# The 32 sample tokens move from the last token group to the second, in a streamed GLA / differential attention / expert-lookup layer

## The chip, the cores and the metric

The kernel runs on one core of a Trainium2 chip. The metric is the device time of one execution in microseconds, as the median of several runs. The core has five engines that run their own instruction streams in order and meet at semaphores: TensorE (PE in the profile, its weight loads PEld), VectorE (DVE), ScalarE (ACT), GpSimd (POOL) and SyncE (SP), which here only issues DMA transfers.

## The reference

One transformer layer is applied to 1024 prompt tokens and to 32 sample tokens (the sample has a cache of 512 past keys and values and its own recurrent state). All weights are shared.

```python
h = modulate(x, norm1_gain, sh1, sc1)           # sh, sc, gt from w_mod; prompt and sample differ
gq, gk, gv, gr, glr, dq, dk, dv, gates = split(h @ w_in)
o_a, gla_state = gla_recurrence(q, k, v, log_a, gla_h0)   # prompt: h0 = 0; sample: h0 = state_gla
y_a = (rmsnorm(o_a, gla_gain) * silu(gr)) @ w_gla_out
o_b = softmax(q1 k1) v - lam * softmax(q2 k2) v           # prompt: mask by chunks of 64; sample: past + own keys
y_b = (rmsnorm(o_b, diff_gain) * (1 - lambda_init)) @ w_diff_out
x = x + gt1 * ((sigmoid(g_a) * y_a + sigmoid(g_b) * y_b) @ w_out)
h2 = modulate(x, norm2_gain, sh2, sc2)
idx, g = top 16 of 128 x 128 product keys, for each of 8 heads      # 128 rows a token
x = x + gt2 * sum over the 128 rows of  g * gelu(h2 . peer_u[idx]) * peer_v[idx]
```

The outputs are x for prompt and sample, the new keys and values, and the two final recurrent states.

## The kernel before, in words

Tokens are cut into tiles: 0 to 7 are the prompt's, 128 tokens each; tile 8 is the sample, 32 tokens. The dense part of the layer (the trunk: projections, recurrence, attention, merge, output projection, product keys) is run in five groups of tiles, `GROUPS` (L33): tile 0; 1 and 2; 3 and 4; 5 and 6; 7 and the sample. Every group reads all weights again, in loads of 1 MB through three buffers (`load_weights`, L1703, issued by SP in the order of `weight_order`, L105). Some loads are used with the tokens as the stationary side of the matmul (`tokens`, L608, matmul on L614: one pass of 256 columns for each tile, however many tokens it has), the others with the tokens streaming (`channels`, L619, matmul on L625: as many columns as the group has tokens). The recurrence goes through a group's tiles one after another with a state held in SBUF, the sample after the prompt. In the last group `store_state` (L1813) writes the prompt's state out, waits for it, and loads the sample's state in its place; `store_state2` (L1825) writes the sample's out. Both stand on SP's queue.

Attention (`attend_plan`, L208) goes through the heads and the tiles of a group in ticks; a tile of over 512 keys needs two parts of transposes and applications, and so two ticks, and its scores fill both halves of the PSUM pair, so that the next tile's scores wait (`wide`, L774). Keys and values of a group are loaded once a head for the largest prompt tile, and once more for the sample (`kv_loads`, L87).

The expert lookup is the larger part of the traffic. A unit (`UNITS`, L47) is 32 tokens with 128 rows each: 32 gathers of 128 rows of 8 KB, 1 MB a gather, issued by GpSimd (L1698) into a ring of nine slots. Two gathers make one step: VectorE takes the two dot products with the token (`dots`, L1644), ScalarE the gelu (L1199), VectorE scales two diagonals (L1655), TensorE adds the weighted rows (L876) and so frees the slots. A unit has 16 steps; there are 33 units, 528 steps: four units for each prompt tile and one, the last, for the sample. Which 128 rows a token takes is chosen by VectorE (`select`, 48 pieces for a tile, of which 30 go beside the product keys for the first tile of a group).

Both parts are interleaved by a planner in Python, `sequence()` (L275), the same order for every engine. First the trunk of tile 0 runs alone, with the selection of its rows and fourteen ticks of the next group's trunk (`EARLY`, L52). After that the 528 steps run in order, and between them the ticks of the trunks of groups 1 to 4, spread evenly by a cost that each tick is given. The trunk of group g must end a number of steps before the first step of its own tiles: 16 for group 1 (`LEAD_1`), 24 for the others (`LEAD`, L51); the last 18 pieces of the selection of its first tile lie in that lead, the selection of a second tile beside the units of the first:

```python
first = [NB * min(u for u in range(NU) if UNITS[u][1] in tiles) for tiles in GROUPS]
ends = [0] + [first[g] - (LEAD if g > 1 else LEAD_1) for g in range(1, NG)]
```

So `first` is 0, 64, 192, 320, 448 and `ends` 0, 48, 168, 296, 424: group 1's trunk is spread over 48 steps, group 2's over 120, those of groups 3 and 4 over 128 each, and the last 104 steps have no trunk beside them.

## Time and profile before

| | before |
|---|---|
| median of 3 runs | 4312.25 us (4308.04 to 4312.65) |
| the profiled execution: span from the first to the last instruction | 4303.9 us (8.35 us less than the median) |
| DMA traffic | 1499.17 MB, of which 1107.36 MB in GpSimd's queue (the gathers) and 388.70 MB in SP's |
| mean DMA rate over the span | 348 GB/s |
| busy: TensorE, VectorE, ScalarE, GpSimd | 72%, 63%, 35%, 29% of the span |
| mean granted TensorE clock | 0.80 of full speed |

The profile is of one execution; its own time beside the span is not given, so the span stands for it. Busy shares are averages over stretches with different limits, and TensorE's busy time is modelled from pipelined matmuls. The DMA share is the mean busy share of the 16 DMA engines. An "L" with a number is a line of the kernel before. Times in the trace count from the first instruction.

### The profile page before, as it was taken

Reading aid. Unit: us, or ns where it says so; the run is one execution under the profiler, and the core shown is the slowest. Engines: PE = TensorE matmul, PEld = TensorE weight load, DVE = VectorE, ACT = ScalarE, POOL = GpSimd, SP = SyncE. Lnnn points to the kernel's source line nnn. Section 1 sums busy time; section 2 is a strip of 40 time slices with the busy share of each in tenths; the row PEclk is TensorE's granted clock in tenths of the full one; section 3 lists DMA queues with packets and bytes.
Section 4 is the critical chain, followed back from the end, with each engine's and each line's share of the span. In section 5 each row is a group of like instructions: output and inputs, shape, how many; then the busy total and the mean of one; then the engine's idle time right before and its main releaser. Section 6 shows DMA issues by size and latency. Waiting matters only on the chain. (4 is left out here: it accounts for less than half of the span.)

```text
span 4303.9 us, 48708 instructions
## 1 busy us (share of the span) xinstructions
PE 3099.8 (72%) x15864; PEld 1982.7 (46%) x15864; DVE 2705.5 (63%) x7617; ACT 1511.1 (35%) x3085; POOL 1254.2 (29%) x1068
## 2 busy tenths in 40 slices
PE   6787798887788769778887679768776677733333
PEld 4676565665555337455554347444433254400000
DVE  1326357337667884477668873577678945776775
ACT  3533366312255651114555540223446611010010
POOL 0000111112233332333223332333334323355553
PEclk8888888898888779898888889888778788855555
DMA  7485767687989989998999899989999999999998
GB/s 261 157 305 189 278 243 267 254 319 307 357 343 375 360 309 390 404 415 354 363 362 366 351 359 384 417 344 402 375 372 386 363 410 415 398 408 415 416 406 336
DMA packets 269363, 1499.17 MB, mean 348 GB/s; under 512 B 44968, under 2 KB 81672, under 8 KB 97464
## 3 DMA queue, kind: packets, MB, share of 16 engines
q0 software_dynamic: 152064, 1107.36, 64.5%
q1 hardware_dynamic: 117048, 388.70, 24.0%
q8 instruction: 128, 2.10, 0.2%
q14 instruction: 123, 1.01, 0.1%
HBM read 1463.49 MB, written 31.36 MB: 347 GB/s over the span
## 5 line engine op out<-in xcount | busy, mean ns | idle before, releaser
L1698 POOL DMA_INDIRECT rt_ring<-in_peer_uv,rt_few_idx x1056 | 1250.9, 1185 | 3021.0 <-PE rt_acc L876 2385.5
L1644 DVE SCALAR_TENSOR_TENSOR rt_ring<-rt_ring,rt_h 128x1024 f32<-128x1024 f32 x1056 | 1265.9, 1220 | 504.7 <-DMA rt_ring<-in_peer_uv,rt_few_idx 481.7
L876 PE MATMUL rt_acc<-rt_ring,rt_diag 128*32 128x512 f32 x4224 | 759.9, 795 | 623.1 <-DVE rt_diag L1655 622.1
L625 PE MATMUL pair<-dense,w 128*128 128x256 f32 (+2 forms) x3056 | 598.6, 355 | 14.0 <-DMA w<-in_weights 12.2
L625 PEld LDWEIGHTS pair<-dense,w 128*128 128x128 f32 x3056 | 518.1, 199 | 128.8 <-issue 64.5
L614 PE MATMUL pair<-w,dense 128*128 128x256 f32 (+1 forms) x2352 | 556.4, 395 | 9.5 <-DVE dense L1300 3.5
L1199 ACT ACTIVATE rt_act_dot<-rt_dot 128x2 f32<-128x2 f32 x528 | 106.1, 202 | 1269.0 <-DVE rt_ring L1644 1262.1
L876 PEld LDWEIGHTS rt_acc<-rt_ring,rt_diag 128*32 128x32 f32 x4224 | 100.1, 122 | 953.4 <-DVE rt_diag L1655 810.1
L614 PEld LDWEIGHTS pair<-w,dense 128*128 128x128 f32 (+1 forms) x2352 | 436.2, 189 | 158.8 <-issue 72.9
L1655 DVE TENSOR_SCALAR rt_diag<-cst,rt_act_dot,rt_few_prob 128x32 f32<-128x32 f32 x1056 | 266.1, 296 | 119.9 <-ACT rt_act_dot L1199 109.5
L625 PE MATMUL bank<-dense,w 128*128 128x256 f32 (+2 forms) x1424 | 276.9, 351 | 1.7 <-DMA w<-in_weights 1.2
L625 PEld LDWEIGHTS bank<-dense,w 128*128 128x128 f32 x1424 | 237.1, 194 | 57.3 <-issue 31.6
L614 PE MATMUL bank<-w,dense 128*128 128x256 f32 (+1 forms) x1104 | 260.8, 393 | 0.3 <-DVE dense L1392 0.3
L614 PEld LDWEIGHTS bank<-w,dense 128*128 128x128 f32 (+1 forms) x1104 | 203.9, 188 | 68.4 <-issue 30.0
L1199 ACT ACT_TABLE_LOAD x171 | 219.4, 1283 | 3.1
L785 PE MATMUL pair<-w,dense 64*128 64x512 f32 (+5 forms) x416 | 121.0, 702 | 105.0 <-ACT dense L1138 99.8
L719 PE MATMUL pair<-dense 128*128 128x16 f32 (+1 forms) x528 | 97.9, 333 | 90.8 <-DVE dense L1421 90.8
L719 PEld LDWEIGHTS pair<-dense 128*128 128x128 f32 (+1 forms) x528 | 100.8, 287 | 106.8 <-issue 103.5
L805 PE MATMUL bank<-w,dense 128*128 128x128 f32 (+2 forms) x640 | 127.1, 352 | 28.7 <-DVE dense L1459 22.8
L805 PEld LDWEIGHTS bank<-w,dense 128*128 128x128 f32 (+2 forms) x640 | 105.1, 240 | 67.1 <-issue 65.1
L1138 ACT ACTIVATE dense<-pair,negmax 128x128 f32<-128x128 f32 (+8 forms) x144 | 104.7, 731 | 67.2 <-PE bank L760 45.8
L1491 DVE TENSOR_REDUCE negmax<-pair 128x1 f32<-128x128 f32 (+8 forms) x144 | 107.8, 752 | 17.4 <-PE pair L785 13.0
(241 smaller groups left out, 3248.5 us busy)
## 6 DMA issues: line engine op xcount, KB each, us to landing
w<-in_weights SPq DMA_DIRECT2D x284, 1024.0 KB
rt_ring<-in_peer_uv,rt_few_idx POOLq DMA_INDIRECT x1056
dense<-scratch_mod SPq DMA_DIRECT2D x18, 512.0 KB, 12.4
dense<-in_x_prompt SPq DMA_DIRECT2D x16, 512.0 KB, 13.5
rt_h<-scratch_h SPq DMA_DIRECT2D x33, 128.0 KB
rt_x<-scratch_x SPq DMA_DIRECT2D x132, 32.0 KB
out_k_prompt<-dense SPq DMA_DIRECT2D x32, 128.0 KB
out_v_prompt<-dense SPq DMA_DIRECT2D x32, 128.0 KB
```

The costliest lines, as they stand in the source:

```text
L614: mm = nc.tensor.matmul(bank[b][0:n, 0:CH], src[:, k, c0:c0 + n], wt[:, k * CH:(k + 1) * CH], start=(k == 0), stop=(k == KC - 1))
L625: mm = nc.tensor.matmul(bank[b][:, 0:n], wt[:, k * CH + j * P:k * CH + (j + 1) * P], src[:, k, 0:n], start=(k == 0), stop=(k == KC - 1))
L719: mm = nc.tensor.matmul(bank[b][0:n, i * GBLK:(i + 1) * GBLK], k_blk[:, i, 0:n], e_blk[:, x % 2, i * GBLK:(i + 1) * GBLK], start=True, sto ...
L785: mm = nc.tensor.matmul(pair[m][0:n, o + c:o + c + w], qd[rows, h, c0:c0 + n], keys_of[rows, c:c + w], start=True, stop=True)
L805: mm = nc.tensor.matmul(bank[5][0:n, 0:VD], mixT[0:w, G % 2, (kt - first) * P:(kt - first) * P + n], v[0:w, kt, :], start=(kt == 0), stop= ...
L876: mm = nc.tensor.matmul(acc[u % 2][a * T:(a + 1) * T, :], diag[b % 2][:, i, :], slot[:, D + c * BANK:D + (c + 1) * BANK], start=(q == 0), ...
L1138: nc.scalar.activation(prob[0:n, x % 2, m, 0:nk], pair[m][0:n, o:o + nk], ACT.Exp, bias=negmax[0:n, x % 2, m:m + 1], accum_out=total[0:n, ...
L1199: nc.scalar.activation(act_dot[:, b % 2, :], dot[:, b % 2, :], ACT.Gelu).then_inc(gelued, 1)
L1491: nc.vector.tensor_reduce(negmax[0:n, x % 2, m:m + 1], pair[m][0:n, o:o + nk], AX.X, ALU.max, negate=True).then_inc(at_maxed[m], 1)
L1644: dt = nc.vector.scalar_tensor_tensor(up, up, 1.0, h2[u % 2][:], ALU.mult, ALU.mult, accum_out=dot[:, b % 2, i:i + 1])
L1655: dg = nc.vector.tensor_scalar(diag[b % 2][:, i, :], stack, act_dot[:, b % 2, i:i + 1], few_prob[u % 2][:, q * B + i:q * B + i + 1], ALU.m ...
L1698: nc.gpsimd.indirect_dma_start(ring[n % RING][:], None, d["peer_uv"], bass.IndirectOffsetOnAxis(ap=few_idx[u % 2][:, c:c + 1], axis=0)).th ...
```

## The change

The sample becomes tile 2 and is put into the second group; the prompt's tiles after it are numbered one higher, and `place(t)` gives a prompt tile's number among the prompt's. The planner's costs, the engines' code for a tile and the 528 steps stay. The groups are then: prompt tile 0; 1 and the sample; 2 and 3; 4 and 5; 6 and 7 (by place). The shorter lead now holds for groups 1 and 2. The sample's selection ends 24 steps earlier within the units of tile 1 than a second tile's does. Since the prompt's recurrence goes on after the sample, its state is written to a scratch tensor in group 1, the sample's loaded and later written out, and the prompt's loaded back; group 2's recurrence waits for that. The keys of group 1 are stored in two runs, since its tiles are no longer neighbours in memory.

```diff
-GROUPS = ((0,), (1, 2), (3, 4), (5, 6), (7, 8))
+SAMPLE = 2
+GROUPS = ((0,), (1, SAMPLE), (3, 4), (5, 6), (7, 8))
+SWAP = [SAMPLE in g for g in GROUPS].index(True)
...
+def width(t):
+    return DEC if t == SAMPLE else P
+def place(t):
+    return NT if t == SAMPLE else t - (t > SAMPLE)
+def row0(t):
+    return place(t) * P
-UNITS = [(t * P + j * T, t, j) for t in range(NT) for j in range(COPIES)] + [(SEQ, NT, 0)]
+UNITS = [(row0(t) + j * T, t, j) for t in range(NT + 1) for j in range(width(t) // T)]
...
-    ends = [0] + [first[g] - (LEAD if g > 1 else LEAD_1) for g in range(1, NG)]
+    ends = [0] + [first[g] - (LEAD if g > 2 else LEAD_1) for g in range(1, NG)]
...
-            n = NB * (COPIES if t < NT else 1)
-            sides.append((tiles[ti + 1], start + 2, start + n - 8, select(tiles[ti + 1], 0)))
+            n = NB * (width(t) // T)
+            early = 3 * NB // 2 if tiles[ti + 1] == SAMPLE else 0
+            sides.append((tiles[ti + 1], start + 2, start + n - 8 - early, select(tiles[ti + 1], 0)))
...
-                    if x < 2 and t == NT:
-                        pe.wait_ge(st_in, 16 * (p + 1))
+                    if x < 2 and t == SAMPLE:
+                        pe.wait_ge(st_in, 16 * (2 * p + 1))
+                    if x < 2 and t == FIRST[SWAP + 1]:
+                        pe.wait_ge(st_in, 16 * (2 * p + 2))
...
-                    c = FIRST[g] * P
-                    sp.dma_start(d["kT"][2 * i:2 * i + 2, :, c:c + n].rearrange("h p t -> p h t"),
-                                 kst[:, k % 2, :, 0:n]).then_inc(kt_out[k % 2], 16)
+                    for c0, c, n in key_runs(g):
+                        sp.dma_start(d["kT"][2 * i:2 * i + 2, :, c:c + n].rearrange("h p t -> p h t"),
+                                     kst[:, k % 2, :, c0:c0 + n]).then_inc(kt_out[k % 2], 16)
...
             def store_state(g, p):
-                if GROUPS[g][-1] != NT:
+                if g not in (SWAP, NG - 1):
                     return
...
+                if g == NG - 1:
+                    sp.dma_start(d["gla_prompt"][0, 0, heads].rearrange("h k v -> k h v"), state[:, heads, :]).then_inc(st_out, 16)
+                    return
+                sp.dma_start(d["state"][heads].rearrange("h k v -> k h v"), state[:, heads, :]).then_inc(st_out, 16)
                 sp.wait_ge(st_out, 16 * (2 * p + 1))
                 sp.dma_start(state[:, heads, :], d["state_gla"][0, 0, heads].rearrange("h k v -> k h v")).then_inc(st_in, 16)
...
             def store_state2(g, p):
...
                 sp.wait_ge(st_out, 16 * (2 * p + 2))
+                sp.dma_start(state[:, heads, :], d["state"][heads].rearrange("h k v -> k h v")).then_inc(st_in, 16)
```

## Rows read from the trace of the kernel before

**Rows 1.** Page part 2, 40 slices of the span: PE and DMA busy tenths, GB/s.

```profile
PE   6787798887788769778887679768776677733333
...
DMA  7485767687989989998999899989999999999998
GB/s 261 157 305 189 278 243 267 254 319 307 357 343 375 360 309 390 404 415 354 363 362 366 351 359 384 417 344 402 375 372 386 363 410 415 398 408 415 416 406 336
```

**Rows 2.** One line's instructions: the gathers on GpSimd, ns min/median/max, first and last start.

```profile
L1698 POOL DMA_INDIRECT rt_ring<-in_peer_uv,rt_few_idx x1056: 935/941/3665, 441.1 to 4274.8; - x176
```

**Rows 3.** Windows by stage: length, each engine's busy us (instructions), TensorE clock, DMA share, GB/s.

```profile
core 0: us, PE busy (x) PEld busy (x) DVE busy (x) ACT busy (x) POOL busy (x), PEclk, DMA share, GB/s
0.00:441.00 441.00, 318.55 (x2076) 265.62 (x2076) 157.85 (x605) 163.59 (x358) 3.36 (x12) 0.85 0.62 223
441.00:1035.00 594.00, 509.51 (x2452) 381.51 (x2452) 294.97 (x906) 239.47 (x510) 105.21 (x103) 0.89 0.76 285
1035.00:1924.00 889.00, 691.40 (x3368) 453.66 (x3368) 607.31 (x1712) 335.51 (x679) 276.30 (x240) 0.85 0.92 363
1924.00:2848.00 924.00, 716.11 (x3560) 471.93 (x3560) 640.45 (x1758) 366.58 (x710) 286.96 (x256) 0.85 0.94 372
2848.00:3758.00 910.00, 656.46 (x3512) 386.06 (x3512) 626.54 (x1720) 356.57 (x693) 318.45 (x256) 0.80 0.96 384
3758.00:4304.00 546.00, 207.79 (x896) 23.97 (x896) 378.37 (x920) 49.39 (x135) 263.97 (x201) 0.51 0.97 396
```

**Rows 4.** The same windows, VectorE's dot products alone (four records a step).

```profile
441.00:1035.00 594.00, 114.24 (x192) 0.89 0.76 285
1035.00:1924.00 889.00, 287.81 (x481) 0.85 0.92 363
...
3758.00:4304.00 546.00, 254.69 (x416) 0.51 0.97 396
```

**Rows 5.** The same view, five units of the last stretch.

```profile
3789.00:4202.00 413.00, 195.99 (x320) 0.50 1.01 413
```

**Rows 6.** Timeline of ScalarE: the first norm of group 1 and of group 2.

```profile
378.08 1.06 ACT L947 ACTIVATE dense<-dense 128x1024 f32<-128x1024 f32 x1 [5.84 <-DMA dense<-in_x_prompt]
...
1040.23 1.06 ACT L947 ACTIVATE dense<-dense 128x1024 f32<-128x1024 f32 x1 [11.61 <-DMA dense<-in_x_prompt]
```

**Rows 7.** Groups by shape, PE, whole span: busy us, mean ns, idle before and releasers.

```profile
L614 PE MATMUL pair<-w,dense 128*128 128x256 f32 x2096 | 498.9, 397 | 9.5 <-DVE dense L1300 3.5 <-DVE state L1400 3.1 <-ACT dense L964 1.5
L625 PE MATMUL pair<-dense,w 128*128 128x256 f32 x1824 | 419.8, 387 | 1.5 <-DMA w<-in_weights 0.9 <-ACT dense L1124 0.5
...
L625 PE MATMUL bank<-dense,w 128*128 128x256 f32 x864 | 199.4, 387 | 1.1 <-DMA w<-in_weights 0.6 <-ACT dense L1124 0.5
...
L625 PE MATMUL pair<-dense,w 128*128 128x160 f32 x608 | 102.0, 329 | 11.0 <-DMA w<-in_weights 10.6 <-ACT dense L1124 0.4
...
L614 PE MATMUL pair<-w,dense 128*32 128x256 f32 x256 | 58.1, 380 | 0.0
L625 PE MATMUL bank<-dense,w 128*128 128x160 f32 x288 | 45.2, 313 | 0.0
...
L785 PE MATMUL pair<-w,dense 64*32 64x512 f32 x32 | 13.1, 897 | 20.2 <-ACT dense L1138 17.9 <-issue 2.3
```

**Rows 8.** Groups by shape, PE, stage C alone.

```profile
L876 PE MATMUL rt_acc<-rt_ring,rt_diag 128*32 128x512 f32 x960 | 157.4, 735 | 91.0 <-DVE rt_diag L1655 91.0
```

**Rows 9.** Windows: group 1's merge.

```profile
785.00:908.00 123.00, 122.53 (x586) 99.60 (x585) 28.72 (x67) 10.86 (x29) 13.27 (x15) 0.98 0.66 248
```

**Rows 10.** Windows: attention of groups 1 and 2.

```profile
698.00:785.00 87.00, 58.17 (x264) 29.49 (x262) 69.93 (x227) 71.57 (x144) 16.41 (x16) 0.73 0.77 282
1431.00:1618.00 187.00, 116.91 (x544) 53.77 (x544) 157.73 (x406) 105.99 (x186) 61.49 (x53) 0.72 0.85 323
```

**Rows 11.** Waits of PE: group 2's attention, then group 4's recurrence.

```profile
PE pair L785 <- ACT dense L1138: 28.5, 15, 5.0
...
PE pair L705 <- DMA state<-in_state_gla: 5.0, 1, 5.0
```

More of the change, by code:

```diff
@@ L61 @@
 ARENA, FILLS = 12936, 8
-def width(t):
-    return P if t < NT else DEC
 def stream(t):
-    return 0 if t < NT else 1
+    return 1 if t == SAMPLE else 0
 def columns(g):
@@ L76, in key_tiles @@
 def key_tiles(t):
-    if t < NT:
-        return [(i, P) for i in range(t + 1)]
+    if t != SAMPLE:
+        return [(i, P) for i in range(place(t) + 1)]
     return [(i, P) for i in range(PAST // P)] + [(PAST // P, DEC)]
@@ L84, in key_count, with key_runs, keys_stored @@
     return sum(n for _, n in key_tiles(t))
+def key_runs(g):
+    if SAMPLE in GROUPS[g]:
+        return [(ti * P, row0(t), width(t)) for ti, t in enumerate(GROUPS[g])]
+    return [(0, row0(FIRST[g]), columns(g))]
+def keys_stored(k):
+    return sum(len(key_runs(i // 4)) for i in range(k % 2, k + 1, 2))
 def kv_loads(g):
-    kinds = [t for t in GROUPS[g] if t == NT or t == max(i for i in GROUPS[g] if i < NT)]
+    kinds = [t for t in GROUPS[g] if t == SAMPLE or t == max(i for i in GROUPS[g] if i != SAMPLE)]
     return [(h, t) for h in range(DH) for t in kinds]
@@ L139, in transfers @@
         return 1
-    return sum(2 if t == NT else 1 for part, h, t in kv_parts(name[0], name[2]))
+    return sum(2 if t == SAMPLE else 1 for part, h, t in kv_parts(name[0], name[2]))
 def load_count(j):
@@ L324, in sequence @@
     assert nxt == NU and pos == len(lane)
+    done = [i for i in fill] + [i for _, ticked, _ in steps for i, _ in ticked]
+    when = {(i[1], i[2]): n for n, i in enumerate(done) if i[0] == "select"}
+    for n, i in enumerate(done):
+        if i[0] == "keys":
+            assert all(t < 2 or when[t - 2, SELECT - 1] < n for t in GROUPS[i[1]]), i
+    assert all(when[t, 0] > when[t - 1, SELECT - 1] for t in range(1, NT + 1))
     return fill, steps
@@ L507, in gla_units @@
         def gla_units(g, last):
-            return [(ti, t, ti * P, width(t), j) for ti, t in enumerate(GROUPS[g]) if (t == NT) == bool(last) for j in range(2)]
+            return [(ti, t, ti * P, width(t), j) for ti, t in enumerate(GROUPS[g]) if (t == SAMPLE) == bool(last) for j in range(2)]
         def gla_base(g, p, last):
@@ L1540, in shift @@
                     dve.wait_ge(bank_made[b], before + 1)
-                dve.wait_ge(scale_in, 16 * (g + 1 + stream(t)))
+                dve.wait_ge(scale_in, 16 * (g + 1 + (t >= SAMPLE)))
                 settle(nc.vector.scalar_tensor_tensor(h2b[t % 2][0:n, :], x1[0:n, ti, :], mrstd[0:n, ti:ti + 1], scale2[0:n, :],
                                                       ALU.mult, ALU.mult))
-                dve.wait_ge(shift_in, 16 * (g + 1 + stream(t)))
+                dve.wait_ge(shift_in, 16 * (g + 1 + (t >= SAMPLE)))
                 nc.vector.tensor_tensor(h2b[t % 2][0:n, :], h2b[t % 2][0:n, :], shift2[0:n, :], ALU.add).then_inc(mx_shifted, 1)
@@ L1624, in select @@
                     for u in range(2):
-                        dve.wait_ge(idx_in[u], 16 * COPIES * 2 * (t - 1))
-                        dve.wait_ge(prob_in[u], 16 * COPIES * 2 * (t - 1))
+                        loaded = sum(v % 2 == u for v in range(NU) if UNITS[v][1] <= t - 2)
+                        dve.wait_ge(idx_in[u], 16 * COPIES * loaded)
+                        dve.wait_ge(prob_in[u], 16 * COPIES * loaded)
                 nc.vector.tensor_copy(idx[t % 2][:], idxf[:]).then_inc(idx_ready, 1)
@@ L1668, in finish @@
                 dve.wait_ge(rows_in[i], 16 * COPIES * (u // 2 + 1))
-                nc.vector.tensor_tensor(y[i][:], acc[i][:, 0:QC], gate2[:, 0 if u < NU - 1 else 1, :], ALU.mult).then_inc(gated2, 1)
+                nc.vector.tensor_tensor(y[i][:], acc[i][:, 0:QC], gate2[:, stream(UNITS[u][1]), :], ALU.mult).then_inc(gated2, 1)
                 dve.wait_ge(gated2, u + 1)
@@ L1711, in load_weights @@
                     for part_, h, t in kv_parts(g, name[1]):
-                        nk = (t + 1) * P
-                        if part_ == "k" and t < NT:
+                        nk = (place(t) + 1) * P
+                        if part_ == "k" and t != SAMPLE:
                             sp.dma_start(dst[:, 0:nk], d["kT"][h, :, 0:nk]).then_inc(at_, 16)
-                        elif part_ == "v" and t < NT:
+                        elif part_ == "v" and t != SAMPLE:
                             sp.dma_start(dst[:, D:D + nk], d["vh"][h, :, 0:nk]).then_inc(at_, 16)
@@ L1789, in rotary @@
                 if 0 <= u < 4 * nt and u % nt == nt - 1:
-                    i, n = u // nt, columns(g)
+                    i = u // nt
                     k = g * 4 + i
@@ L1820, in store_state @@
                 heads = slice(2 * p, 2 * p + 2)
-                sp.dma_start(d["gla_prompt"][0, 0, heads].rearrange("h k v -> k h v"), state[:, heads, :]).then_inc(st_out, 16)
+                if g == NG - 1:
+                    sp.dma_start(d["gla_prompt"][0, 0, heads].rearrange("h k v -> k h v"), state[:, heads, :]).then_inc(st_out, 16)
+                    return
+                sp.dma_start(d["state"][heads].rearrange("h k v -> k h v"), state[:, heads, :]).then_inc(st_out, 16)
                 sp.wait_ge(st_out, 16 * (2 * p + 1))
@@ L1826, in store_state2 @@
                 for j in range(2):
-                    b, before = sessions["kv", g, p, NT, j]
+                    b, before = sessions["kv", g, p, SAMPLE, j]
                     sp.wait_ge(bank_free[b], before + 1)
@@ L1858, in shift @@
                     sp.wait_ge(mx_shifted, t + 1)
-                    sp.dma_start(d["h2"][t * P:t * P + n], h2b[t % 2][0:n, :]).then_inc(h2_out[t % 2], 16)
-                    sp.dma_start(d["x1"][t * P:t * P + n], x1[0:n, ti, :]).then_inc(x1_out, 16)
-                if 0 < k < len(tiles) and tiles[k] == NT:
-                    sp.wait_ge(mx_shifted, NT)
+                    sp.dma_start(d["h2"][row0(t):row0(t) + n], h2b[t % 2][0:n, :]).then_inc(h2_out[t % 2], 16)
+                    sp.dma_start(d["x1"][row0(t):row0(t) + n], x1[0:n, ti, :]).then_inc(x1_out, 16)
+                if 0 < k < len(tiles) and tiles[k] == SAMPLE:
+                    sp.wait_ge(mx_shifted, SAMPLE)
                     sp.dma_start(scale2, d["mod"][1:2, 2 * D:3 * D].to_broadcast([P, D])).then_inc(scale_in, 16)
@@ L1900, in store @@
             def store(u):
[L1901 removed]
+                row, t, j = UNITS[u]
                 sp.wait_ge(y_ready, u + 1)
[L1903 removed]
+                dst = d["y_prompt"][0, row:row + T] if t != SAMPLE else d["y_sample"][0]
                 for a in range(COPIES):
@@ L1934, in _ @@
                 sp.sem_clear(s)
-SCRATCH = {"mod": (2, 4 * D), "kT": (DH, P, TOK), "vh": (DH, P, (NT + 1) * VD), "x1": (TOK, D), "h2": (TOK, D)}
+SCRATCH = {"mod": (2, 4 * D), "kT": (DH, P, TOK), "vh": (DH, P, (NT + 1) * VD), "x1": (TOK, D), "h2": (TOK, D), "state": (GH, GDK, GDV)}
 def _unit(i, name):
```

36 lines of the change are left out of this document (17 added, 19 removed).

## The prediction, made before the changed kernel was run

> **What bounds the kernel now.** I read the page's 40 slices first, then cut the span where the work changes. The slices [rows 1] show three regimes. In the first four the DMA share swings between 0.4 and 0.8; from about slice 11 on it is 0.8 to 0.9 and more at 309 to 417 GB/s; in the last five TensorE is at 3 tenths while the DMA stays full. The first gather is issued at 441.1 us [rows 2], and the groups' first norms mark the rest [rows 6], so six stages add up to the span [rows 3]: A, 441 us, tile 0's trunk, no gathers; B, 594 us, group 1's trunk; C, 889 us, group 2's; D, 924 us, group 3's; E, 910 us, group 4's; F, 546 us, gathers alone.
>
> Four dot-product records make one step, so B holds 48 steps, C 120 and F 104 [rows 4]; D and E hold 128 each by the planner's numbers (`ends` in `sequence()`). Which wait ends last differs by stage. In F the DMA is busy 0.97 of the time and TensorE 0.38: 80 steps take 413 us, 5.16 us a step, with the DMA at 1.01 [rows 5]. In B TensorE decides: it is busy 510 of 594 us, the DMA 0.76 [rows 3], and in group 1's merge TensorE is busy 122.5 of 123 us at 248 GB/s [rows 9]. C to E lie between, DMA 0.92 to 0.96, TensorE 0.72 to 0.78 [rows 3]. A step that runs beside a trunk is therefore cheap where TensorE has the last word and costs the full 5.16 us where the DMA has it.
>
> **What the change moves.** The 528 steps, the five passes over the weights and nearly all bytes stay; where the steps lie changes. By the planner the groups' first steps become 64, 144, 272 and 400 (64, 192, 320 and 448 before), because group 1 brings four units and one instead of eight. With `LEAD_1` (16) now for groups 1 and 2 and `LEAD` (24) for 3 and 4, trunks end at steps 48, 128, 248 and 376. So B keeps 48 steps, C falls from 120 to 80, D from 128 to 120, E keeps 128, and F grows from 104 to 152. A: same work, 0 (fourteen ticks of group 1's lane run in it as before).
>
> **F**: 48 more steps at 5.16 us [rows 5]: **+248**.
>
> **D**: 8 fewer steps at 5.16, -41. The last 18 pieces of the selection of group 3's first tile are now squeezed into five steps at the head of D, as they are at the head of C today; C's DMA share is 0.02 below D's [rows 3], 18 us of 889, of which I give this squeeze half, +10. **-31**.
>
> **E**: it becomes a D with longer keys: two full tiles, 128 steps. D takes 924 [rows 3]; 128 more keys a unit I put at +5, between 0 and 10: from C to D 256 more keys, eight more ticks and eight more steps (41 us) together cost 35 us [rows 3]. 929 against 910: **+19**.
>
> **B**: the 32 tokens replace 128. Loads whose tokens are the stationary side gain nothing: 380 ns with 32 columns, 397 with 128 [rows 7]. Loads whose tokens stream do: 2688 matmuls of 256 columns cost 619.2 us of busy time, 230 ns each, and 896 of 160 columns 147.2 us, 164 ns [rows 7]; 896 of them in a group, 66 ns less each: -59, on the path, since TensorE is the limit here [rows 9]. Against it stands the attention. The sample has 544 keys, so it needs two transposed parts a head: eight more ticks, at 87 us for 24 [rows 10] 3.6 us each, +29; and over 512 keys both score banks are taken, so that TensorE waits for the exponentials, 20.2 us of idle at the sample's scores in E [rows 7], half of it taken, +10. The swap of the recurrence's state (prompt out, sample in, sample out, and new: prompt in again) holds SP's queue, with the weight loads behind it; in E TensorE waits 5.0 us for it once [rows 11]. Its four stores are each waited for, and B's trunk has less gather work to wait beside, so I take +8, between 5 and 4 x 5 = 20. The new reload, 256 KB for each half, is waited for by TensorE only at the head of group 2's recurrence, hundreds of us later: 0; were it late, the weighted sums behind it on TensorE would wait too. On SP, group 1's keys and values now come as 16 loads each instead of 8, the sample's in two transfers, 32 more in all, and its keys are stored in two runs, four more; they go by beside the attention, and cost something only if the three weight buffers run dry there, which the upper bound covers. **-12**, bounds -54 (attention free, swap 5) and +10 (all 20.2 us, swap 20).
>
> **C** is the large term. 40 steps leave it. What one gives back is not shown; bounds: TensorE's own time in a step, 157.4 us for 120, 1.3 us [rows 8], and the DMA price, 5.16 us [rows 5]. Between them B and C give a slope: 889 less 594 over 72 steps, 4.1. About 30 us of it is the attention (C has eight more ticks, and keys past 512), and some 45 us of B's trunk ran ahead of 441 (group 1's first norm starts at 378, [rows 6]), which leaves 3.1. C's own end of that line lies nearer the DMA limit (0.92 against 0.76), so the last 40 steps go above the mean: I take 3.8, 152 us. Its groups change too: tiles of 384 and 512 keys instead of 512 and 640, so 24 attention ticks for 32 and no tile past 512, whose wait cost 28.5 us in C [rows 11], mostly beside other work: -20. **-172**, so 717 us; bounds -72 and -226.
>
> Sum: -12 - 172 - 31 + 19 + 248 = **+52** on a span of 4303.9, so 4356. The three runs' median, 4312.25, stands 8.35 us over that profiled span; carried over, **4364 us**. 0.2% is 8.6 us, about what a measurement of this kernel tells from no change.
>
> **Two rules against the rows.** Rows first: steps cost 5.16 us alone [rows 5], and less than that in C. The Trainium skill, Perfetto Trace Analysis, section Optimization Strategy, says that a kernel whose most-contended engine changes over time may gain by interleaving those regimes. The change does the reverse, lengthening the one stretch where TensorE idles; read so the rule speaks against it, and its sign is that of my sum. The Trainium skill, DMA: Bandwidth & Descriptors, section Issuing engines are not separate DMA queues, says that transfers from all queues end up on the same 16 engines and interleave. Were those engines the limit throughout, C would give back 40 x 5.16 and the sum would be -2 rather than +52; B's DMA share of 0.76 says that they are not, C's 0.92 that they nearly are.
>
> **Rivals.** *Neutral*: C is paced by the DMA, each step leaving gives back 5.16: 206 + 20 = 226, sum -2, **4310 us**. For: 0.92, and slices at 400 GB/s and over. Against: the same 0.92 against 0.97 in F, and C's attention at 0.85 [rows 10]. Chance 0.09. *Faster*: the same, and the freed streaming in B turns wholly into time, because the attention there keeps to 24 ticks' length beside TensorE's other waits: B -51 (59 less 8), sum -12 - 172 becomes -51 - 226, in all -41, **4271 us**. The sign turns at a step price in C of 5.1 us with B as I have it, at 4.1 us with B at -51. For: B's TensorE share of 0.86. Against: C's DMA idle time, 0.08 of 889 or 71 us, would have to fall to some 56 (663 us less 607 busy) while its trunk gets denser. Chance 0.14. *TensorE takes C over*: 80 steps leave too little gather work to fill the trunk's time, a step gives back only 2.2 us (between 1.3 and 3.1): 88 + 20, sum +116, **4428 us**. For: TensorE at 0.86 in B, 0.78 in C. Against: C would then be 781 us, and TensorE, at 691 less 52 for the steps and about 30 for the attention, 609 us, busy 0.78 of it, below the 0.86 that B sustains; my 717 puts it at 0.85. Chance 0.11. *The change does not do what it says*: the step counts follow from constants, so I see no room for it beyond the pieces of the sample's selection, now within 30 steps instead of a tile's 54; if they came late, the gathers of unit 8 would pause, and that is inside the range. My forecast has the remaining 0.66.
>
> **Numbers.** Slower by over 0.2%: 0.66 and 0.11, 0.77. Within 0.2%: 0.09. Faster: 0.14. The range runs from 4300, which takes in the neutral case, to 4410, C's slope at about 2.7; outside it lie most of the faster case and the worse half of TensorE's.
>
> **What the changed profile should show.** First gather at about 441. Stages near 441, 582, 717, 893, 929 and 794 us with 48, 80, 120, 128 and 152 steps in the last five; the last stretch at 5.16 us a step and TensorE's clock near 0.5; C at a DMA share of 0.85 to 0.88, below today's 0.92; streaming matmuls of 160 columns before 1030 us and none after; merge of group 1 under 95 us; group 1's attention near 125. I am wrong if C is under 680 us, if B loses more than 40, or if F's steps get cheaper than 5.1.

## The result, and the profile after

The changed kernel is slower: 4389.08 us median against 4312.45 (four runs each), ratio 1.0195 with a 95% interval of 1.0167 to 1.0224. The forecast was 4364 us, slower, with a range of 4300 to 4410. The profiled execution of the changed kernel has a span of 4382.6 us, 78.7 more than that of before; the sum of the prediction was +52.

The page of the changed kernel, part 2, the lines that answer to [rows 1]:

```profile
PE   6786787777888798688867976878669773333333
...
DMA  7484766798888789899989998999889999999998
GB/s 256 155 316 161 279 264 245 292 350 340 308 338 302 271 336 385 319 373 369 371 333 355 385 417 350 374 377 374 335 343 379 406 397 411 416 417 407 413 414 331
```

The full stretch with TensorE at 3 tenths is now seven slices long instead of five, and its rates are among the best of the run, 407 to 417 GB/s before the last slice. What became worse are slices 7 to 17: 245 to 385 GB/s, mean 317, where [rows 1] has 254 to 404, mean 335.

The windows of the six stages, columns as in [rows 3]:

```profile
0.00:443.00 443.00, 322.68 (x2076) 260.63 (x2076) 157.19 (x605) 163.33 (x358) 3.35 (x12) 0.83 0.61 220
443.00:1031.00 588.00, 456.36 (x2484) 308.96 (x2484) 284.93 (x866) 227.16 (x493) 109.23 (x103) 0.83 0.79 299
1031.00:1768.00 737.00, 610.41 (x2944) 429.93 (x2944) 488.47 (x1466) 304.73 (x615) 176.51 (x160) 0.87 0.84 321
1768.00:2654.00 886.00, 693.22 (x3448) 460.10 (x3448) 612.99 (x1710) 358.58 (x700) 270.47 (x240) 0.85 0.93 366
2654.00:3590.00 936.00, 735.39 (x3608) 480.10 (x3608) 646.86 (x1761) 375.43 (x712) 295.23 (x256) 0.84 0.94 369
3590.00:4383.00 793.00, 304.53 (x1304) 35.03 (x1304) 518.42 (x1214) 70.11 (x195) 381.47 (x297) 0.50 0.98 401
```

The dot products alone in B, C and F (four records a step), and 80 steps of F, as in [rows 4] and [rows 5]:

```profile
443.00:1031.00 588.00, 113.62 (x192) 0.83 0.79 299
1031.00:1768.00 737.00, 189.89 (x321) 0.87 0.84 321
3590.00:4383.00 793.00, 372.65 (x608) 0.50 0.98 401
```

```profile
3690.00:4103.00 413.00, 196.44 (x321) 0.50 1.01 413
```

| stage | steps before, after | us before | us after | difference | predicted |
|---|---|---|---|---|---|
| A | 0, 0 | 441 | 443 | +2 | 0 |
| B | 48, 48 | 594 | 588 | -6 | -12 |
| C | 120, 80 | 889 | 737 | -152 | -172 |
| D | 128, 120 | 924 | 886 | -38 | -31 |
| E | 128, 128 | 910 | 936 | +26 | +19 |
| F | 104, 152 | 546 | 793 | +247 | +248 |

The step counts are those forecast. The share of the DMA that is not busy, times the stage's length, says much the same: by the two-digit shares B to F left about 322 us of DMA time idle before and 375 now (C alone 71 and 118), 54 of the 79 us lost.

Four phases of the changed kernel, in the order merge of group 1, attention of group 1, attention of group 2, merge of group 2; the first two answer to [rows 9] and the first of [rows 10]:

```profile
828.00:912.00 84.00, 80.57 (x577) 73.12 (x578) 26.22 (x68) 7.60 (x26) 12.52 (x14) 0.98 0.92 360
708.00:828.00 120.00, 72.81 (x360) 35.33 (x360) 76.80 (x225) 74.50 (x155) 20.57 (x20) 0.69 0.71 253
1365.00:1496.00 131.00, 82.74 (x360) 40.00 (x360) 118.91 (x337) 91.44 (x162) 33.94 (x28) 0.72 0.75 276
1496.00:1621.00 125.00, 124.97 (x613) 99.00 (x609) 38.57 (x88) 10.43 (x30) 21.84 (x22) 0.99 0.82 305
```

Group 1's merge went from 123 to 84 us and its attention from 87 to 120. Group 2's merge still has TensorE busy for all of its 125 us, and the DMA at 0.82: here a step is not what ends last.

### The profile page after: what moved, and what is told of

The parts are those of the page before. It is cut to its first block and busy times, and to the rows that moved or that the text cites. A ratio compares the mean times of both kernels' runs of the same rounds, so it can differ in the third digit from the quotient of the medians.

```text
span 4382.6 us, 48702 instructions
## 1 busy us (share of the span) xinstructions
PE 3122.6 (71%) x15864; PEld 1974.7 (45%) x15864; DVE 2708.9 (62%) x7617; ACT 1499.3 (34%) x3073; POOL 1236.3 (28%) x1068
## 3 DMA queue, kind: packets, MB, share of 16 engines
q14 instruction: 124, 1.01, 0.1%
## 5 line engine op out<-in xcount | busy, mean ns | idle before, releaser
L1732 POOL DMA_INDIRECT rt_ring<-in_peer_uv,rt_few_idx x1056 | 1232.9, 1168 | 3117.3 <-PE rt_acc L909 2483.1
L909 PE MATMUL rt_acc<-rt_ring,rt_diag 128*32 128x512 f32 x4224 | 782.5, 820 | 676.4 <-DVE rt_diag L1689 675.5
L656 PE MATMUL pair<-dense,w 128*128 128x256 f32 (+2 forms) x3056 | 584.5, 349 | 3.4 <-DMA w<-in_weights 2.2
L656 PEld LDWEIGHTS pair<-dense,w 128*128 128x128 f32 x3056 | 505.7, 194 | 110.9 <-issue 60.2
L818 PEld LDWEIGHTS pair<-w,dense 64*128 64x128 f32 (+1 forms) x416 | 50.2, 246 | 160.7 <-issue 157.8
```

Of the source, the lines that this page charges most:

```text
L656: mm = nc.tensor.matmul(bank[b][:, 0:n], wt[:, k * CH + j * P:k * CH + (j + 1) * P], src[:, k, 0:n], start=(k == 0), stop=(k == KC - 1))
L818: mm = nc.tensor.matmul(pair[m][0:n, o + c:o + c + w], qd[rows, h, c0:c0 + n], keys_of[rows, c:c + w], start=True, stop=True)
L909: mm = nc.tensor.matmul(acc[u % 2][a * T:(a + 1) * T, :], diag[b % 2][:, i, :], slot[:, D + c * BANK:D + (c + 1) * BANK], start=(q == 0), ...
L1732: nc.gpsimd.indirect_dma_start(ring[n % RING][:], None, d["peer_uv"], bass.IndirectOffsetOnAxis(ap=few_idx[u % 2][:, c:c + 1], axis=0)).th ...
```

## The experiments

In what follows a stage's length is read from one profiled execution. The changed kernel was run twice (last of the experiments), and its stages agree within 5 us; smaller differences say nothing. Between kernels a stage of the same program scatters more: E, which is the same in the kernel before, in the first experiment, and with a lead of 10 and of 8, took 910, 891, 896 and 909 us. So a difference of under 20 us in one stage of one profile is not taken as an effect unless a phase or a second run shows it too.

### C made thin with the sample left where it was

```diff
-    ends = [0] + [first[g] - (LEAD if g > 1 else LEAD_1) for g in range(1, NG)]
+    ends = [0] + [first[g] - (0, LEAD_1, 64, LEAD, LEAD)[g] for g in range(1, NG)]
...
-            sides.append((tiles[ti + 1], start + 2, start + n - 8, select(tiles[ti + 1], 0)))
+            sides.append((tiles[ti + 1], start + 2, start + n - 8 - (24 if g == 1 else 0), select(tiles[ti + 1], 0)))
```

> The kernel before, with the sample left in the last group; only group 2's trunk is made to end 64 steps ahead of its tiles instead of 24 (and the second selection of group 1 24 steps earlier, so that it is done). So C holds 80 steps, D 168, and E and F keep 128 and 104. Theory (a thin C starves the gathers: a step that leaves C gives back about 3.3 us, and costs 5.2 us where the DMA is the limit): C 889 less 40 x 3.3, about 757, D 924 plus 40 x 5.2, about 1130, total slower by 60 to 85 us although the stretch without a trunk is as long as before, ratio 1.014 to 1.020. Rival 1 (the loss is the longer stretch alone at the end, where TensorE idles): F is 546 as before, so no change within 10 us. Rival 2 (the loss is what the sample brings into group 1): no change either, B 594.

Ratio 1.0098 (1.0071 to 1.0126). C to F, columns as in [rows 3], then the dot products of C and D:

```profile
1036.00:1805.00 769.00, 623.08 (x3024) 441.58 (x3024) 495.89 (x1466) 318.40 (x628) 175.64 (x160) 0.86 0.81 312
1805.00:2904.00 1099.00, 812.09 (x3904) 498.04 (x3904) 755.57 (x2005) 383.57 (x760) 387.88 (x336) 0.80 0.97 389
2904.00:3795.00 891.00, 652.22 (x3512) 382.53 (x3512) 626.21 (x1718) 357.04 (x693) 313.98 (x256) 0.81 0.98 391
3795.00:4341.00 546.00, 207.41 (x896) 23.99 (x896) 378.40 (x921) 49.37 (x135) 261.93 (x201) 0.51 0.97 395
```

```profile
1036.00:1805.00 769.00, 190.17 (x321) 0.86 0.81 312
1805.00:2904.00 1099.00, 404.92 (x673) 0.80 0.97 389
```

C holds 80 steps in 769 us: 40 steps gave back 120 us, **3.0 us each**, with the same tiles and the same attention as before. D holds 168 steps in 1099 us: 40 steps cost 175, 4.4 each. F is 546 us as before, and B 593 for 594. So both rivals fall: a thinner C costs time with the last stretch untouched and with the sample away. The theory's loss of 60 to 85 us was too high, since D took its steps at 4.4 instead of 5.2 us and E came out 19 us shorter, within the scatter of that stage.

The attention of group 2 in this kernel, to be held against the third row of the four phases above:

```profile
1370.00:1546.00 176.00, 102.39 (x485) 54.01 (x481) 138.07 (x368) 103.42 (x177) 41.21 (x36) 0.73 0.64 242
```

176 us with 18 steps here, 131 with 15 in the changed kernel. Three steps at 3 us are 9 of the 45, so shorter keys and 24 ticks for 32 are worth some 36 us there. The whole stage, with 80 steps in both kernels, is 769 us here and 737 in the changed kernel: 32 us. Together, 120 and 32 are the 152 us that C lost.

The 3.0 us are a mean over phases that differ. Merge and output projection of group 2 (the latter with the shift behind it), first in the kernel before, then here:

```profile
1618.00:1754.00 136.00, 132.90 (x656) 100.27 (x656) 54.51 (x123) 13.74 (x39) 33.45 (x32) 0.98 0.99 386
1754.00:1829.00 75.00, 47.34 (x244) 28.31 (x240) 41.72 (x88) 15.56 (x30) 24.92 (x22) 0.81 1.02 416
```

```profile
1546.00:1671.00 125.00, 125.00 (x600) 99.23 (x600) 36.73 (x86) 11.77 (x31) 20.23 (x20) 0.99 0.84 319
1671.00:1726.00 55.00, 42.56 (x213) 28.79 (x209) 31.89 (x66) 14.74 (x26) 16.14 (x14) 0.88 1.01 409
```

Counted by the dot products, the merge lost 6 steps and 11 us (1.8 each) with TensorE busy throughout, the output projection 4 steps and 20 us (5.0 each) with the DMA at 1.02 and 1.01. The attention, 187 us before [rows 10], lost 8 steps and 11 us, 1.4 each, with neither full.

### The sample in the third group

```diff
-SAMPLE = 2
-GROUPS = ((0,), (1, SAMPLE), (3, 4), (5, 6), (7, 8))
+SAMPLE = 4
+GROUPS = ((0,), (1, 2), (3, SAMPLE), (5, 6), (7, 8))
...
-    ends = [0] + [first[g] - (LEAD if g > 2 else LEAD_1) for g in range(1, NG)]
+    ends = [0] + [first[g] - (LEAD if g not in (1, SWAP + 1) else LEAD_1) for g in range(1, NG)]
```

> The changed kernel with the sample in the third group instead of the second: groups of 1, 2, 1 and the sample, 2, 2 tiles; the last stretch has 152 steps as in the changed kernel, B is that of the kernel before. Theory (40 steps less in one covered stage, 48 more alone; where the sample stands matters little): B 594, C (120 steps, light trunk) about 855, D (80 steps) about 765, E 936, F 793, total about 4385, ratio 1.014 to 1.021. Rival 1 (the early sample's attention and state swap in B, where nothing covers them, are the loss): they stand in a DMA-bound stage now, total back to about 4320 to 4340, ratio under 1.008. Rival 2 (what B gains from the lighter group is worth much): slower than the changed kernel by 30 us or more, ratio over 1.025.

Ratio 1.0313 (1.0286 to 1.0339). With the short lead now at group 3 its stages hold 48, 120, 88, 120 and 152 steps (the expectation had 80 and 128 for D and E). B is 592 us. C to E:

```profile
1035.00:1909.00 874.00, 626.59 (x3320) 369.45 (x3320) 592.16 (x1673) 324.71 (x661) 276.56 (x240) 0.79 0.94 374
1909.00:2708.00 799.00, 649.62 (x3168) 457.27 (x3168) 523.88 (x1514) 333.07 (x650) 203.67 (x176) 0.86 0.85 325
2708.00:3643.00 935.00, 726.16 (x3544) 482.43 (x3544) 625.18 (x1709) 356.32 (x691) 273.46 (x240) 0.85 0.89 349
```

The theory falls, and rival 2's number came true, with part of its reason. C with the sample is 874 us against 889: where the DMA is at 0.94, the streaming columns saved buy only 15 us, with as many attention ticks as before. In D the thin stage now has 40 attention ticks of tiles past 512 keys, where the changed kernel's thin C has 24: 88 steps in 799 us. And E lost 8 steps without getting shorter than the changed kernel's, 935 against 936. So the second group is a better place than the third. B itself gains only 6 us there, but it takes in the sample's eight extra attention ticks at no loss, and the stage that is made thin is then the one with the least attention. This reason is read from the stages; no run tests it.

### The attention of the sample in B

```diff
-    return [(i, P) for i in range(PAST // P)] + [(PAST // P, DEC)]
+    return [(i, P) for i in range(PAST // P)]
```

> The changed kernel with the sample attending only to its 512 past keys (its own 32 are left out of scores and sums; the loads stay). Then its scores fit one half of the PSUM pair and one tick a head does instead of two: 24 ticks instead of 32 in group 1. Theory (the eight ticks and the wait on the single score pair cost about 39 us of B): group 1's attention 120 us becomes 85 to 92, B 588 becomes 550 to 560, total 25 to 40 us less than the changed kernel, ratio to the kernel before about 1.011. Rival (the attention's ticks lie beside waits on other things): B falls by under 10 us, ratio 1.017 or more.

Ratio 1.0127 (1.0105 to 1.0149); by the medians, 4358.44 against 4389.08 and 4390.10 in the repeat, 31 us less than the changed kernel. The profiled execution was the slowest of its four runs, with a span of 4370.8 against 4382.6 and 4393.5. Group 1's attention:

```profile
713.00:811.00 98.00, 62.98 (x288) 29.15 (x288) 69.20 (x209) 73.42 (x147) 17.75 (x16) 0.66 0.78 281
```

98 us instead of 120, and B 572 instead of 588. The second part and the shared score pair cost 22 us of the 33 by which that attention grew. The total is inside the theory's bounds; the phase and B fell less than it said, so it was somewhat too high there. The other 11 us of the attention are not traced.

### The swap of the state

```diff
-                if g not in (SWAP, NG - 1):
+                if g != NG - 1:
...
-                    if x < 2 and t == SAMPLE:
-                        pe.wait_ge(st_in, 16 * (2 * p + 1))
-                    if x < 2 and t == FIRST[SWAP + 1]:
-                        pe.wait_ge(st_in, 16 * (2 * p + 2))
+                    if x < 2 and t == SAMPLE:
+                        b, before = sessions["kv", g, p, FIRST[g], j]
+                        pe.wait_ge(bank_free[b], before + 1)
...
-                sp.wait_ge(st_out, 16 * (2 * p + 2))
-                sp.dma_start(state[:, heads, :], d["state"][heads].rearrange("h k v -> k h v")).then_inc(st_in, 16)
...
-            sp.wait_ge(st_out, 96)
+            sp.wait_ge(st_out, 64)
```

> The changed kernel without the swap of the recurrence's state: the sample goes on from the prompt's state and the prompt from the sample's; three of the four transfers of each half and the waits for them on SP's queue and on TensorE are left out. Theory (the swap costs about 8 us of B): group 1's recurrence 179 us becomes 165 to 175, total 5 to 15 us less than the changed kernel. Rival 1 (the holds on SP's queue delay weight loads at several places): 20 us or more less. Rival 2 (hidden): within 3 us of the 179.

Ratio 1.0182 (1.0162 to 1.0201). Group 1's recurrence here and in the changed kernel:

```profile
487.00:658.00 171.00, 141.52 (x681) 89.81 (x676) 72.54 (x221) 94.88 (x212) 32.87 (x32) 0.81 0.72 276
```

```profile
491.00:670.00 179.00, 144.97 (x680) 91.88 (x680) 73.32 (x224) 95.01 (x212) 34.05 (x32) 0.79 0.71 273
```

171 us against 179, B 584 against 588, total 4381 against 4389 and 4390. In the changed kernel TensorE waits in that phase, among others, for the state:

```profile
PE pair L752 <- DVE dense L1454: 23.7, 4, 6.6
PE pair L738 <- DMA state<-in_state_gla: 7.9, 2, 4.6
```

Twice, 7.9 us together. The phase is 8 us shorter without the swap, as the theory said; B as a whole is 4 us shorter, which alone would show nothing. The swap costs about what was taken for it, 8 us.

### The longer lead for group 2

```diff
-    ends = [0] + [first[g] - (LEAD if g > 2 else LEAD_1) for g in range(1, NG)]
+    ends = [0] + [first[g] - (LEAD if g > 1 else LEAD_1) for g in range(1, NG)]
```

> The changed kernel with the lead of group 2 back at 24 steps, so that the last 18 pieces of the selection of group 3's first tile have 14 steps again instead of 5. C then holds 72 steps and D 128. Theory (a step that leaves C gives back 3.0 us and costs 4.4 to 5.2 us in D; the squeeze at D's head costs about 14 us, 110 us for its first phase against 96 for the same 13 steps before): C 737 becomes about 713, D 886 becomes 886 + 38 - 14, about 910, total within 10 us of the changed kernel. Rival 1 (the squeeze costs nothing): D about 922, total 12 to 16 us slower than the changed kernel. Rival 2 (the squeeze is a main cause of the loss): 20 us or more faster than it.

Ratio 1.0260 (1.0238 to 1.0282), 25 us slower than the changed kernel by the medians (4414.79 against 4390.10 in the repeat): none of the three. C and D:

```profile
1038.00:1742.00 704.00, 597.90 (x2880) 429.39 (x2880) 466.67 (x1417) 294.69 (x600) 156.99 (x144) 0.88 0.83 313
1742.00:2688.00 946.00, 717.72 (x3512) 473.37 (x3512) 635.36 (x1761) 354.64 (x704) 290.70 (x256) 0.84 0.92 360
```

C gave back 33 us for 8 steps, D took 60. The phase at D's head did become shorter, 96 us for 110, but D's recurrence went from 213 to 230 us and its attention from 217 to 248 with two steps more. The repeat of the changed kernel has 218 us for the same attention, so the 217 is no accident of one execution. The two, changed kernel first:

```profile
2141.00:2358.00 217.00, 135.73 (x681) 68.54 (x682) 180.53 (x448) 132.44 (x216) 74.92 (x62) 0.75 0.87 337
```

```profile
2129.00:2377.00 248.00, 144.90 (x692) 73.60 (x688) 189.92 (x478) 123.20 (x210) 79.74 (x68) 0.73 0.82 310
```

Within them ScalarE's gelu waited 24 and 81 us for VectorE's dot products. Two experiments on this follow. What this run leaves is that the short lead for group 2, a part of the change, is worth keeping: without it the change would cost 2.6%.

### Half of the merge's matmuls left out in a thin and in a thick stage

```diff
-                for k in range(KC):
+                kc = KC // 2 if key[0] == "mg" and key[1] in (2, 3) else KC
+                for k in range(kc):
                     mm = nc.tensor.matmul(bank[b][:, 0:n], wt[:, k * CH + j * P:k * CH + (j + 1) * P], src[:, k, 0:n],
-                                          start=(k == 0), stop=(k == KC - 1))
+                                          start=(k == 0), stop=(k == kc - 1))
```

> The changed kernel, but in the merge of groups 2 and 3 each matmul group sums only half of its eight blocks, so half of TensorE's work there is left out and the loads stay. Theory (with 80 steps TensorE sets C, with 120 steps and more the DMA nearly does): group 2's merge, 125 us at 305 GB/s for 11 steps, falls to 90 to 98 us; group 3's, 130 us at 370 GB/s for 15 steps, only to 114 to 120; C 25 to 35 us shorter, D 8 to 16, total 35 to 50 us less than the changed kernel. Rival 1 (the DMA sets both): both fall by under 12 us. Rival 2 (TensorE sets both alike): both fall by 30 us or more.

Ratio 1.0093 (1.0072 to 1.0113). The merges of group 2 and group 3 here, then that of group 3 in the changed kernel (that of group 2 is the last of the four phases above):

```profile
1505.00:1597.00 92.00, 73.76 (x354) 50.91 (x354) 38.09 (x86) 10.53 (x30) 22.01 (x23) 0.92 0.95 381
2337.00:2451.00 114.00, 82.85 (x388) 54.17 (x384) 51.63 (x114) 11.99 (x35) 32.89 (x30) 0.87 1.01 416
```

```profile
2358.00:2488.00 130.00, 130.00 (x641) 99.90 (x642) 51.56 (x115) 11.62 (x35) 30.69 (x29) 0.99 0.96 369
```

In the thin stage 125 us became 92, in the thick one 130 became 114, where the DMA share reaches 1.01. Both are inside the theory's bounds and outside the rivals'. With 80 steps TensorE sets the merge; with 120 it does too, but the DMA follows after 16 us. For the merge this is why a step that leaves C gives back less than a step costs in F; the other phases were not tested in this way.

### Steps from C into B

```diff
-LEAD, LEAD_1, GAP = 24, 16, 1
+LEAD, LEAD_1, GAP = 24, 10, 1
...
-            sides.append((tiles[0], ends[g] + GAP, first[g] - 10, select(tiles[0], JOINT)))
+            sides.append((tiles[0], ends[g] + GAP, first[g] - (6 if g == 1 else 10), select(tiles[0], JOINT)))
```

> The kernel before with group 1's trunk ending 10 steps ahead of its tiles instead of 16 (the last 18 selection pieces of its first tile in steps 55 to 58): B holds 54 steps, C 114. Theory (a step costs 1.3 to 3 us beside B's trunk, where TensorE sets the time, and gives back 3 to 4.4 us when it leaves C): B 594 becomes about 607, C 889 becomes about 867, total 4 to 14 us faster than before, ratio 0.997 to 0.999. Rival (the selection comes too late for the gathers of the next tile, and the ring runs dry for some of B's 12 us steps): slower by 10 us or more.

Ratio 0.9949 (0.9934 to 0.9964), 4281.02 us: faster than both kernels. B to E of this kernel, then the dot products of B:

```profile
451.00:1048.00 597.00, 514.57 (x2508) 382.10 (x2508) 311.25 (x944) 246.78 (x521) 118.17 (x115) 0.89 0.81 305
1048.00:1910.00 862.00, 679.74 (x3312) 451.83 (x3312) 589.67 (x1674) 331.95 (x671) 252.71 (x228) 0.85 0.92 359
1910.00:2838.00 928.00, 726.55 (x3560) 477.41 (x3560) 641.01 (x1758) 366.50 (x710) 294.61 (x256) 0.83 0.94 371
2838.00:3734.00 896.00, 646.62 (x3512) 380.01 (x3512) 626.65 (x1719) 357.19 (x693) 313.80 (x256) 0.81 0.97 389
```

```profile
451.00:1048.00 597.00, 128.44 (x216) 0.89 0.81 305
```

Six more steps cost B 3 us and gave back 27 in C. The theory's 607 us for B was too high: beside a trunk that TensorE limits, a step is nearly free. The kernel with the earlier selections, below, has the same B and C and repeats both: 598 and 866 us. E is 14 us shorter than before and A 10 longer, neither of them in that repeat (911 and 444); so of the 24 us between the spans only B and C, which make up just that, are accounted for.

### A lead of 8, and two attempts on the attention

```diff
-LEAD, LEAD_1, GAP = 24, 10, 1
+LEAD, LEAD_1, GAP = 24, 8, 1
...
-            sides.append((tiles[0], ends[g] + GAP, first[g] - (6 if g == 1 else 10), select(tiles[0], JOINT)))
+            sides.append((tiles[0], ends[g] + GAP, first[g] - (4 if g == 1 else 10), select(tiles[0], JOINT)))
```

> As e7_lead10, with a lead of 8 for group 1: B holds 56 steps, C 112, and the selection of its first tile ends with step 60 of 64. Theory (a step costs about 0.5 us more beside B's trunk and gives back 4.5 us when it leaves C, as e7_lead10's 597 and 862 us show): 8 us under e7_lead10, ratio 0.992 to 0.994. Rival (the selection is now too late, and the ring runs dry once): 5 us or more above e7_lead10, ratio 0.996 or more.

Ratio 1.0004 (0.9992 to 1.0017): no better than before. The theory falls, and the rival's number came true. B is 599 us for 56 steps, but C is 870 for 112. The first phase of C here, and with a lead of 10:

```profile
1057.00:1179.00 122.00, 90.50 (x402) 62.48 (x402) 83.35 (x235) 39.26 (x77) 25.60 (x24) 0.80 0.75 279
```

```profile
1054.00:1165.00 111.00, 85.26 (x392) 58.53 (x392) 81.30 (x221) 39.01 (x74) 25.91 (x24) 0.84 0.80 308
```

11 us longer at the same 13 steps. VectorE's waits there for ScalarE's part of the norms of the tokens and of the keys (L951, L976) add up to 25 us against 9, its waits for gathers to 9 against 6, so the ring running dry, the rival's reason, is the smaller part; that the selection, squeezed against the start of group 2, delays the norms was not tested. D (935) and E (909) are longer than with a lead of 10 too, by 7 and 13 us, without a known reason.

```diff
-            items += lane[:cut] + [("dots", b)] + lane[cut:]
+            items += lane + [("dots", b)]
```

This was put into the kernel with the longer lead for group 2, and into the one with a lead of 10:

> The kernel of e3_lead24 (changed kernel, lead 24 for group 2), with ScalarE's gelu of a step put after all the ticks of that step instead of between their two halves. In group 3's attention there ScalarE's gelu waited 81 us for VectorE's dot products, against 24 us in the changed kernel and 47 in the kernel before, with the attention 248, 217 and 238 us long. Theory (the gelu stands ahead of the attention's exponentials on ScalarE and holds them; how much depends on how steps fall on the attention's ticks): D's attention 248 becomes 205 to 230, and attention elsewhere shrinks too, total 40 to 90 us less than e3_lead24, ratio to the kernel before 1.005 to 1.016. Rival (the gelu then comes late for the diagonals and the weighted sums, which free the ring): D no shorter, total as e3_lead24 or slower, ratio 1.024 or more.

> The kernel of e7_lead10 (kernel before, lead of group 1 10 instead of 16) with the same move of the gelu. Theory: the attention of groups 2 to 4 shrinks by 10 to 25 us each where the DMA leaves room, total 20 to 60 us under e7_lead10, ratio 0.981 to 0.990, faster than both kernels. Rival (a late gelu): no faster than e7_lead10, ratio 0.995 or more.

Ratios 1.0313 (1.0287 to 1.0339) and 1.0005 (0.9994 to 1.0017), both slower than without the move. D's attention in the first of them:

```profile
2147.00:2391.00 244.00, 148.94 (x693) 75.24 (x689) 189.22 (x477) 125.13 (x213) 82.78 (x68) 0.70 0.83 316
```

244 us against 248: the theory falls. The gelu's place is not what stretches that attention; a later gelu costs B 15 us in both kernels (605 and 612, for 590 and 597), and no other stage makes up for it.

```diff
-            sides.append((tiles[ti + 1], start + 2, start + n - 8, select(tiles[ti + 1], 0)))
+            sides.append((tiles[ti + 1], start + 2, start + n - 8 - (24 if g > 1 else 0), select(tiles[ti + 1], 0)))
```

> The kernel of e7_lead10, with the selections of the second tiles of groups 2 to 4 ended 24 steps earlier, so that in D and E they fall into the recurrence's phase and hardly into the attention's (28 of 35 attention steps of D had selection pieces beside them, 22 of 32 in the changed kernel, 27 of 34 in e3_lead24, whose attention was 31 us longer than the changed kernel's). Theory (attention ticks are a chain of short hops through VectorE, and selection pieces in that queue stretch it): D's attention 242 falls to 205 to 225, E's 219 to 195 to 210, the recurrence grows by less, total 15 to 40 us under e7_lead10, ratio 0.985 to 0.991. Rival (the pieces cost the same wherever they lie): attention shorter by as much as the recurrence is longer, total within 8 us of e7_lead10, ratio 0.993 to 0.997.

Ratio 0.9954 (0.9936 to 0.9972), the same as with a lead of 10 alone. D's attention here and there:

```profile
2297.00:2528.00 231.00, 147.68 (x752) 75.30 (x752) 183.99 (x406) 137.10 (x219) 87.22 (x70) 0.77 0.89 348
```

```profile
2293.00:2535.00 242.00, 156.40 (x753) 77.45 (x750) 200.90 (x494) 138.86 (x220) 85.00 (x69) 0.74 0.88 343
```

231 against 242 us, while D's recurrence became 230 instead of 224 us and D as a whole 924 instead of 928. The rival holds, as far as differences of this size tell: the pieces cost about the same wherever they lie. Why the attention of D took 217 us in one kernel and 248 in another stays open.

### The changed kernel once more

> The changed kernel once more, on the chip of these runs, so that the others stand beside it: 4380 to 4395 us, ratio 1.017 to 1.022, B, C, D, E and F within 6 us of 588, 737, 886, 936 and 793.

4390.1 us, ratio 1.0196 (1.0175 to 1.0217), stages 591, 735, 891, 939 and 794 us: as expected.

## Why the prediction was right, point by point

**What bounds the kernel.** Right, and now tested: halving TensorE's work takes 33 us from a merge beside few steps and 16 from one beside many; six more steps in B cost 3 us. None of the three signs of being wrong appeared. F runs at 413 us for 80 steps, as in [rows 5].

**F**, +248: measured +247.

**C**, -172: measured -152, the largest miss, three quarters of the 27 us by which the sum fell short, and it lies in two numbers that partly cancel. The prediction had a slope of 3.1 us a step between B and C after its corrections and then raised it to 3.8 because C stands nearer the DMA's limit. The first experiment measures 3.0: 120 us where 152 was said. So this term was mis-sized. That a step pays more near the DMA's limit was not the mistake, since the output projection, with the DMA at 1.02, gave back 5.0 a step. It was to take the whole stage for one that lies near that limit: its merge, where TensorE stays busy throughout, gave back 1.8, and its attention 1.4. Over fewer steps the price is not settled: 33 us for 8 (from 80 to 72), 27 and, in the repeat, 23 for 6 (from 120 to 114), 19 for 8 (from 120 to 112). The other half of the term was too small: 24 ticks and shorter keys are worth 32 us, not 20.

**B**, -12: measured -6. The streaming loads did what was said and a little more: the 160-column matmuls of the changed kernel, and the stationary loads with the tokens of a full tile, are

```profile
L645 PE MATMUL pair<-w,dense 128*128 128x256 f32 x2096 | 494.7, 394 | 17.4 <-DMA w<-in_weights 7.0 <-DVE dense L1333 4.4 <-DVE dense L1546 2.5
...
L656 PE MATMUL pair<-dense,w 128*128 128x160 f32 x608 | 87.4, 302 | 1.6 <-DMA w<-in_weights 1.6
...
L656 PE MATMUL bank<-dense,w 128*128 128x160 f32 x288 | 43.7, 310 | 0.4 <-ACT dense L1157 0.4
```

131.1 us for 896, 146 ns each, where the rows of before had 164, taken beside a busier DMA. The merge fell by 39 us and the matmuls of the product keys by 20. The attention took 33 of it back (39 was said), the swap 8 (8 was said). Two things were not seen: the output projection and shift of group 1 went from 52 to 59 us, and VectorE's wait there for the modulation rows (`scratch_mod`), which the sample has of its own, from 15 to 27; and the stationary loads of B were busy for 153 us instead of 144. The 7.0 us that TensorE waited for weights in the stationary loads lie in C (5.3 us) and hardly in B (1.1).

**D**, -31: measured -38. The squeeze of the selection at its head cost 14 us (110 us for the first phase with 13 steps, 96 before), where +10 was said; that the keys are shorter by one tile was left out; and a step in D cost 4.4 us in the first experiment, where 5.16 was taken. That the sum of these came out near is in part luck.

**E**, +19: measured +26. Two full tiles with 128 steps made it longer than D before by 12 us rather than 5; the difference is within the scatter of that stage.

**The rivals.** The neutral one needed a step to give back 5.16 us in C, the faster one 4.1 and all of B's streaming; 3.0 was measured, so the change was further from both than thought. TensorE taking C over, at 2.2 us a step, was as near to what happened as the forecast was, by the price of a step: the measured 3.0 lies midway between its 2.2 and the forecast's 3.8. By C's length, 737 us, the forecast's 717 was nearer than its 781. C's DMA share, 0.84, is just under the 0.85 to 0.88 forecast.

**The two rules.** The Trainium skill, Perfetto Trace Analysis, section Optimization Strategy, had the sign right: what was moved out of an interleaved stretch cost more where it went (5.16 us) than it gave back (3.0). The Trainium skill, DMA: Bandwidth & Descriptors, section Issuing engines are not separate DMA queues, says that all queues share the same 16 DMA engines; the merge of group 3 with half its matmuls agrees, where weights and gathers together keep the DMA share at 1.01. Those engines do not set C throughout: its share fell to 0.84.

**The level.** 8.35 us were carried from span to median; the changed kernel's median lies 6.5 us above its span, so the measurement is 25 us above the forecast: 27 from the sum (78.7 for 52), less 2 from this.

## What to carry to other kernels

When work is moved between stretches with different limits, price it twice: by what it gives back where it leaves and by what it costs where it goes. A straight line between two measured stretches (here 3.1 us) was a better price than the same line bent by argument (3.8); the measured one was 3.0. Better still is to price each phase of the stretch by what it waits for, since one stage held prices from 1.4 to 5.0 us. And a stretch that the other engine limits takes more of the moved work almost free, up to a point: six steps from C into B made the kernel 0.5% faster, eight made it no faster, and the change, which takes 40 steps out of C and 8 out of D to the end, made it 2% slower.

## What was not expected of the hardware

In B TensorE's granted clock fell from 0.89 to 0.83 of full speed (a mean over a stretch of its two levels, 1.2 and 2.4 GHz) when its busy share fell from 0.86 to 0.78; in the recurrence's phase it fell from 0.87 to 0.79. The 640 matmuls of B's stationary loads, as many as before, were busy for 153 us instead of 144, so part of the lighter work seems to have been given back in slower matmuls; no run separates the clock from other reasons. And the same attention phase, 40 ticks with 32 to 34 steps, took 217 us in one order of the work and 248 in another; the place of the gelu does not explain it, that of the selection moved such a phase by only 11 us, and it is left open.
